# Halo products of a sigmoid-gated pair of units: from three fp32r passes per k-tile to four fp32 column strips

## The edit

The halo of `sig` and `val` now goes the way of the other haloed units: `HALO_PAIRS` also holds their chunks (two pairs each, four visits in all), `halo_rows` makes per chunk and k-tile four fp32 matmuls of 32 stationary columns (`HOf`) and 128 moving ones, each strip one tile of 128 channels, so that the result stands as 4 x 32 partitions by 128 columns. `HOz` and its `hlo` go. `sg` and `vl` of the halo work on 128 x 128 instead of 32 x 512. `gt` turns the halo by two fp32 matmuls of 64 rows against the identity in place of four transposes. `Plan` gets the new costs and needs. The diff, cut:

```diff
 def halo_pairs():
-        if u[0] in ("o1", "gu", "d1"):
+        if u[0] in HALOED:
 TOOK / TOOK_MM:
-'gt': 1.74  'sig': 2.78  'val': 2.78
+'gt': 1.0   'sig': 1.38  'val': 1.38
 Plan.halo_ready:
+        if u[0] in ("sig", "val"):
+            return [("hhi", 4, 2)]
 Plan.token_norm:
-            if (r, i) != (2, 2):
+            if i < 2:
                 self.put("dve", 0.6, "hlo", r, i, after=[("hhi", r, i)])
 Plan.mixers_two:
-            put("act", 0.5, "sg", i, after=[self.done(("sig",))])
-            put("dve", 0.6, "vl", i, after=[self.done(("val",)), ("sg", i)])
-        put("pe", 1.0, "gt", 0, after=[("vl", 0), ("vl", 1), ("hlo", 4, 2)])
+            put("act", 0.5, "sg", i, after=[self.halo_done(("sig",)) if i else self.done(("sig",))])
+            put("dve", 0.6, "vl", i, after=[self.halo_done(("val",)) if i else self.done(("val",)), ("sg", i)])
+        put("pe", 1.0, "gt", 0, after=[("vl", 0), ("vl", 1), ("hhi", 4, 2)])
 program:
-        HOz, HOf = sb("HOz", [P, KT, 2 * HALO], F32R), sb("HOf", [P, KT, HALO])
+        HOf = sb("HOf", [P, KT, HALO])
-        sgm = prod = [sb("sgm_own", [P, HALF]), sb("sgm_halo", [HALO, HALF])]
+        sgm = prod = [sb("sgm_own", [P, HALF]), sb("sgm_halo", [P, P])]
 ACT sg (DVE vl alike):
-                    A(sgm[c][:], PS[0:HALO if c else P, BANK["sig",][c], :], ACT.Sigmoid).then_inc(s["sg"], 1)
+                    A(sgm[c][:], PS[:, BANK["sig",][c], 0:P if c else HALF], ACT.Sigmoid).then_inc(s["sg"], 1)
 DVE hlo:
-                        TTo(HOz[:, :, HALO:], PS[:, 7, 0:KT * HALO].rearrange("p (k t) -> p k t", k=KT),
-                            HOz[:, :, 0:HALO].bitcast(F32), ALU.subtract).then_inc(s["hlo"], 1)
 PE operand_ready:
                 elif u == ("sig",):
                     pe.wait_ge(*at("hlo", 4, m // 2))
-                    pe.wait_ge(*at("hlo", 4, 2))
 PE by_columns:
-                    if u[0] in ("sig", "val"):
-                        high, low = HOz[:, k, 0:HALO], HOz[:, k, HALO:]
-                        sets.append((PS[0:HALO, BANK[u][1], :], ((high, wh), (low, wh), (high, wl))))
...
 PE halo_rows:
+                if u[0] in ("sig", "val"):
+                    for k in (2 * m, 2 * m + 1):
+                        for q in range(4):
+                            at_col = (k - 2 * m) * HALF + q * P
+                            last = mm(PS[32 * q:32 * q + 32, BANK[u][-1], 0:P], HOf[:, k], raw(n)[:, at_col:at_col + P],
+                                      start=k == 0, stop=k == KT - 1)
+                    return last
 PE hm:
+                    elif u[0] in ("sig", "val"):
+                        pe.wait_ge(*at("hhi", 4, 2))
 PE gt:
-                    for q in range(4):
-                        tr(PS[:, 5 + q // 2, (q % 2) * NQ:(q % 2) * NQ + HALO], prod[1][:, q * P:(q + 1) * P], ident[0:HALO, 0:HALO])
+                    for half in range(2):
+                        rows = slice(64 * half, 64 * half + 64)
+                        mm(PS[:, 5 + half, 0:2 * NQ].rearrange("p (g t) -> p g t", g=2)[:, :, 0:HALO], prod[1][rows], ident[rows, rows], start=True, stop=True)
```

More of the change, by code:

```diff
@@ L226 @@
     'K': 1.39, 'V': 1.44, 'd1': 1.38, 'f1': 1.36, 'f2': 1.4, 'gu': 1.38, 'k': 1.38, 'o1': 1.38, 'o2': 1.4, 'q':
-    2.75, 'qb': 2.65, 'sig': 2.78, 'uu': 1.39, 'v': 1.38, 'val': 2.78, 'vv': 1.37, 'z': 2.84}
+    2.75, 'qb': 2.65, 'sig': 1.38, 'uu': 1.39, 'v': 1.38, 'val': 1.38, 'vv': 1.37, 'z': 2.84}
 class Plan:
@@ L263, in products @@
                     if u[0] in ROWS or u[0] in COLS:
-                        us = 12 * 0.213 if u[0] in ("sig", "val") else 6 * 0.213
+                        us = 6 * 0.213
                     else:
@@ L505, in turned @@
         def turned(r, halo=True):
-            return lambda m: [("hlo", r, m // 2)] + [("hlo", r, 2)] * (halo and r == 4)
+            return lambda m: [("hlo", r, m // 2)]
         stream(("o1",), lambda m: [("ol", 7)] if m == 0 else [("alo_", 3)] if m == GH else [])
@@ L551, in mixers_two @@
         e = OWN / 960 + 0.07
-        put("dve", 0.6, "gate_table", 0, after=[("sguload", 0), ("hlo", 2, 2)])
+        put("dve", 0.6, "gate_table", 0, after=[("sguload", 0), ("hlo", 2, 1)])
         put("pe", 0.9, "gbias", 0, after=[("gate_table", 0), ("alo_", 3)])
@@ L565, in mixers_two @@
         put("dve", 0.2, "cadd", 0, after=[("ccopy", 0), ("conv0", DVE_PARTS - 1)])
-        put("pe", 0.2, "cmean", 0, after=[("cadd", 0), ("hlo", 4, 2)])
+        put("pe", 0.2, "cmean", 0, after=[("cadd", 0), ("hhi", 4, 2)])
         put("dve", 0.1, "cneg", 0, after=[("cmean", 0)])
@@ L1022, in _ @@
                         else:
-                            A(HOf[:] if r == 2 else HOz[:, :, 0:HALO], PS[:, 7, 0:KT * HALO].rearrange("p (k t) -> p k t", k=KT), ACT.Copy)\
+                            A(HOf[:], PS[:, 7, 0:KT * HALO].rearrange("p (k t) -> p k t", k=KT), ACT.Copy)\
                                 .then_inc(s["hhi"], 1)
@@ L1184, in _ @@
                 elif name == "sg":
-                    act.wait_ge(*at(*plan.done(("sig",))))
-                    A(sgm[c][:], PS[0:HALO if c else P, BANK["sig",][c], :], ACT.Sigmoid).then_inc(s["sg"], 1)
+                    act.wait_ge(*at(*(plan.halo_done(("sig",)) if c else plan.done(("sig",)))))
+                    A(sgm[c][:], PS[:, BANK["sig",][c], 0:P if c else HALF], ACT.Sigmoid).then_inc(s["sg"], 1)
                 elif name == "gv":
@@ L1276, in _ @@
                         TTo(HOl[:, mine], heads(5 + k), HOh[:, mine].bitcast(F32), ALU.subtract).then_inc(s["hlo"], 1)
-                    else:
-                        TTo(HOz[:, :, HALO:], PS[:, 7, 0:KT * HALO].rearrange("p (k t) -> p k t", k=KT),
-                            HOz[:, :, 0:HALO].bitcast(F32), ALU.subtract).then_inc(s["hlo"], 1)
                 elif name == "rcopy":
@@ L1524, in _ @@
                 elif name == "vl":
-                    dve.wait_ge(*at(*plan.done(("val",))))
+                    dve.wait_ge(*at(*(plan.halo_done(("val",)) if c else plan.done(("val",)))))
                     dve.wait_ge(*at("sg", c))
-                    TTo(prod[c][:], PS[0:HALO if c else P, BANK["val",][c], :], sgm[c][:], ALU.mult).then_inc(s["vl"], 1)
+                    TTo(prod[c][:], PS[:, BANK["val",][c], 0:P if c else HALF], sgm[c][:], ALU.mult).then_inc(s["vl"], 1)
                 elif name == "conv0":
@@ L1633, in bank_free @@
             def bank_free(u):
-                for b in BEFORE[u][:-1] if u[0] in ("o1", "gu", "d1") else BEFORE[u]:
+                for b in BEFORE[u][:-1] if u[0] in HALOED else BEFORE[u]:
                     if b is not None:
@@ L1651, in by_columns @@
                     k, cols = 2 * m + j, slice(j * HALF, (j + 1) * HALF)
-                    sets = [(PS[:, BANK[u][0], :], ((HOh[:, k], wh), (HOl[:, k], wh), (HOh[:, k], wl)))]
-                    if u[0] in ("sig", "val"):
-                        high, low = HOz[:, k, 0:HALO], HOz[:, k, HALO:]
-                        sets.append((PS[0:HALO, BANK[u][1], :], ((high, wh), (low, wh), (high, wl))))
-                    for dst, passes in sets:
-                        for i, (h, w) in enumerate(passes):
-                            last = mm(dst, h, w[:, n % 4, cols], start=k == 0 and i == 0, stop=k == KT - 1 and i == len(passes) - 1)
+                    for i, (h, w) in enumerate(((HOh, wh), (HOl, wh), (HOh, wl))):
+                        last = mm(PS[:, BANK[u][0], :], h[:, k], w[:, n % 4, cols], start=k == 0 and i == 0, stop=k == KT - 1 and i == 2)
                 return last
```

## The computation

```python
h = rms_norm(x, norm1_g[l])
proj = jnp.einsum('bsd,dc->bsc', h, w_in[l])
u_a, v_a = proj[..., :D_A], proj[..., D_A:2 * D_A]
val_b, gate_b = proj[..., 2 * D_A:2 * D_A + D_B], proj[..., 2 * D_A + D_B:]
a_out = spatial_gating(u_a, v_a, ...)
g = val_b * jax.nn.sigmoid(gate_b)
c = causal depthwise convolution of g, 31 taps
b_out = silu(group layer norm(c))
x = x + concatenate([a_out, b_out]) @ w_out[l]
```

## Baseline

| | us |
|---|---|
| median of 3 runs | 857.43 (856.31 to 865.86) |
| the profiled execution | 856.55 |
| its span on the slowest core (core 3), first to last instruction | 854.8 |
| PE busy in the span | 756.0 (88%) |
| DVE busy | 530.2 (62%) |
| ACT busy | 438.7 (51%) |
| POOL busy | 176.2 (21%) |
| DMA, mean rate over the span | 149 GB/s |

### One profiled run, no edit

One profiled execution on the slowest core, in us unless ns is written; L12 is line 12 of the kernel. 1 busy time (PEld: TensorE's weight loads), 2 busy tenths in 40 slices (PEclk: granted clock), 3 DMA queues, 4 the chain that ended last, 5 costly groups with the idle time before them and its releaser, 6 DMA issues.

```text
span 854.8 us, 13408 instructions; the slowest of 8 cores (837.3 to 854.8 us)
## 1 busy us (share of the span) xinstructions
PE 756.0 (88%) x5150; PEld 608.0 (71%) x5150; DVE 530.2 (62%) x933; ACT 438.7 (51%) x674; POOL 176.2 (21%) x238
## 2 busy tenths in 40 slices
PE   0999798999999999989799599979993997798896
PEld 0788576899998879779466476756762696587785
DVE  5557966757564334423434556679866396678885
ACT  6547736444332224313334456567745428577774
POOL 6600163015100001000000199974400000000000
PEclk9899999999899999999789899899996999799998
DMA  8432136033261114355000476547568443669892
GB/s 259 134 122 75 50 108 133 26 106 88 64 162 53 38 35 135 88 184 181 7 1 9 171 263 232 197 157 250 185 229 291 143 152 113 207 219 348 290 341 105
DMA packets 35966, 127.06 MB, mean 149 GB/s; under 512 B 4304, under 2 KB 4960, under 8 KB 35648
## 3 DMA queue, kind: packets, MB, share of 16 engines
q1 hardware_dynamic: 32112, 113.21, 40.3%
q0 software_dynamic: 3792, 13.01, 6.0%
HBM read 121.99 MB, written 4.21 MB: 148 GB/s over the span
## 4 chain that ended last, share of the span: by engine, by line
PE 68%; POOL 8%; DVE 7%; issue 6%; DMA 6%; ACT 4%; SPq 0%; POOLq 0%; ACTq 0%; DVEq 0%
PE PS L1658 13%; PE PS L1644 10%; PE PS L1711 5%; PE PS L1712 5%; PE PS L1713 5%; PE PS L1703 5%; POOL diag L916 4%; PE PS L1600 4%; DMA raw<-in_w 3%; PE PS L1670 2%; PE PS L1958 2%; PE PS L1794 2%; PE PS L1888 2%; PE PS L1984 2%; PE PS L1876 2%
## 5 line engine op out<-in xcount | busy, mean ns | idle before, releaser
L1249 DVE TENSOR_TENSOR wl<-raw,wh 128x1024 fp32r<-128x1024 f32 x206 | 256.9, 1262 | 94.5 <-ACT wh L989 93.1
L989 ACT ACTIVATE wh<-raw 128x1024 fp32r<-128x1024 f32 x206 | 216.0, 1056 | 164.4 <-PE PS L1713 49.4
L1711 PE MATMUL PS<-hh,wh 128*128 128x512 f32 (+2 forms) x288 | 110.8, 385 | 5.3 <-DVE hl L1273 3.3
L1712 PE MATMUL PS<-hl,wh 128*128 128x512 f32 (+2 forms) x288 | 105.6, 367 | 0.0
L1713 PE MATMUL PS<-hh,wl 128*128 128x512 f32 (+2 forms) x288 | 105.4, 366 | 0.0
L1658 PE MATMUL PS<-wh,HOh 128*128 128x512 f32 x184 | 78.2, 425 | 5.1 <-ACT relu L1183 3.4
L1658 PE MATMUL PS<-wh,HOl 128*128 128x512 f32 x184 | 75.6, 411 | 0.0
L1658 PE MATMUL PS<-wl,HOh 128*128 128x512 f32 x184 | 75.4, 410 | 0.0
L1711 PEld LDWEIGHTS PS<-hh,wh 128*128 128x128 f32 x288 | 56.9, 197 | 14.6 <-DVE hl L1273 3.7
L916 POOL TENSOR_SCALAR diag<-ident,par 128x128 f32<-128x128 f32 x74 | 66.0, 908 | 0.0
L1713 PEld LDWEIGHTS PS<-hh,wl 128*128 128x128 f32 x288 | 56.8, 197 | 9.3
(11 more groups left out here) (341 smaller groups left out, 1411.7 us busy)
## 6 DMA issues: line engine op xcount, KB each, us to landing
raw<-in_w SPq DMA_DIRECT2D x206, 512.0 KB, 5.1
wide<-in_wide POOLq DMA_DIRECT2D x5, 512.0 KB, 5.0
X<-in_x SPq DMA_DIRECT2D x8, 256.0 KB, 7.1
X<-in_x SPq DMA_DIRECT2D x2, 1024.0 KB, 10.4
sqw<-in_x POOLq DMA_DIRECT2D x8, 256.0 KB, 3.4
l_s<-LT POOLq DMA_DIRECT2D x2, 1024.0 KB, 6.6
TT<-t_s POOLq DMA_DIRECT2D x8, 256.0 KB, 5.9
t_s<-TT POOLq DMA_DIRECT2D x2, 520.0 KB, 9.2
```

The lines of the kernel that those rows point to most:

```text
L989: A(wh[:, c % 4], raw(c), ACT.Copy).then_inc(s["whi"], 1)
L1249: TTo(wl[:, c % 4], raw(c), wh[:, c % 4].bitcast(F32), ALU.subtract).then_inc(s["wlo"], 1)
L1711: mm(dst, wh[:, c % 4, cut], hh[:, k, cols], start=k == 0, stop=False)
L1712: mm(dst, wh[:, c % 4, cut], hl[:, k, cols], start=False, stop=False)
```

## Measured

The edit saved 1.1% of the run time.

The changed kernel took 849.81 us (median of six runs) against 858.94 us of the kernel before; the ratio, taken without disturbed runs, is 0.989, 95% interval 0.985 to 0.993. A second measurement, for which 0.990 to 0.992 was expected, gave 850.83 against 858.04 us, ratio 0.992 (0.989 to 0.995). The forecast of 849.0 against 856.55 is a ratio of 0.991 and lies in both intervals. The changed kernel is faster by 0.8 to 1.1%; both intervals leave out no change, but not by much. In microseconds the medians differ by 9.1 and by 7.2, too far apart to check a sum of 7.5 made of tenths.

A forecast was written before the change was run, and what follows sets the result against it. PE was taken as the bound from 661 to 717 us; -11.2 + 3.9 - 1.0 + 0.8 = -7.5 us takes the profiled 856.55 to 849.0 us. Own range 846.5 to 851.5, wider range 845.0 to 856.0.

The forecast's parts named there:

- The bound: Sigmoid unit to convolution: PE is busy throughout, so a microsecond taken off PE between 661 and 717 comes off the time.
- Removal and visits: On PE, 48 halo matmuls at 0.234 us go (-11.2 us) and four halo visits come (2 x 1.93 = 3.9 us).
- Weight loads: In the new halo visits: loads stay hidden beside products of 128 columns, so they were counted at no cost.
- the first rival: Four halo visits: bare weight loads make them last twice as long, 7.8 us, giving 852.9 us; chance 0.12.
- The start: Sigmoid unit: PE no longer waits for the halo's low part (`HOz`) on DVE; gain 1.0 us, bounds 0 and 1.0.
- The loads that now wait: Weight loads of the next unit and later wait for halo visits to free raw slots; loss 0.8 us.
- The timetable of the visits: From start at 660.6: sigmoid products to 668.0, its visits to 670.0, value products to 675.6, its visits to 677.5.
- The cover of 2.7 us: Ahead of the value-side unit: its first chunk is ready at 674.8, 2.7 us before PE wants it.
- the second rival: Sigmoid's visits placed behind the value products: load lands late, PE stalls 2.9 us, giving 851.9 us; chance 0.18.
- The loss of 0.8 before the convolution: Convolution starts some 5.9 us after the value unit instead of 5.1, the turned halo's copy standing behind late loads' copies.
- DVE's share: The halo's smaller sigmoid and product on ACT and DVE, which have time: counted 0, within 0.2 us either way.
- The order redrawn elsewhere: Changed costs reorder all engines, costing at 717.20 to 724.57 and the norm before: some 5 us lost, 854; chance 0.09.

The follow-up runs named there:

- e9: Kernel before the change without the sigmoid and value units' three halo passes, nothing in their place: stretch from turning of normed rows to `o2` 56.90 us, 10.2 shorter.
- e1: Changed kernel with every product of the four new halo visits made twice: stretch from turning to `o2` 62.91 us, 3.5 to 3.6 more.
- e3: Changed kernel with 64 moving columns in place of 128 in the new halo visits: two visits 1.10 us (1.95 before), stretch from turning to `o2` 58.81 us.
- e7: Changed kernel with the `HOz` operation and its wait put back, other orders kept: turning to `sig` 3.98 us against 2.89, stretch to `o2` 60.77 us.
- e6: Changed kernel with `sig`'s visits moved behind `val`'s products: stretch from turning to `o2` 66.07 us, 6.6 to 6.7 more; whole time 860.31 us.
- e2: Changed kernel with all four tiles of a visit in one strip: two visits 7.17 us, stretch from turning to `o2` 69.56 us, whole time 865.24 us.
- e5: Changed kernel with all four visits right behind `sig`'s first chunk: stretch from turning to `o2` 59.61 us, nothing gained.
- e8: Changed kernel with each unit's visits behind the second of its four chunks: ratio to the kernel before 0.993, stretch from turning to `o2` 59.90 us.

## Looking back

### Why the prediction was right, and where it was wrong

**The bound: right.** PE ends this stage. It lost 7.1 to 7.3 us between `sig` and T, and the convolution starts 7.7 to 7.8 us earlier, counted from the turning.

**Removal and visits: right in their sum.** Forecast -11.2 + 3.9 = -7.3, measured -7.1 to -7.3. The parts: removal -10.7 between `sig` and T (e9); of the missing 0.5 some 0.2 is e9's own wait for `wl` at T, and the stay at the lower clock differs between cores by more than the rest. Visits +3.6 to 3.9 (e1, and 2 x 1.95 by the timeline). The switches between 128 and 32 stationary columns that went with the halo products gave nothing on top, as the forecast had it from its rows; the new steps between products and strips cost 0.1 us each, which it had at nothing.

**Weight loads: right, by a wide margin.** Four weight loads of 110 ns each lie beside a round of 0.12 us, and of 0.07 in e3; the first rival, 852.9, was not seen. Part 3 of "TensorE: Matmul & The Clock Gate" in the Trainium skill lets a load run beside matmuls only where its row group differs. In the visits all strips use all 128 rows, so the measurement decides against that sentence here.

**The start: right.** 1.0 forecast, 1.09 measured (e7).

**The loads that now wait: the step that failed.** The timetable of the visits was met within 0.3 us after the start, but "a load alone lands in 3.5 us, and a burst brings 512 KB every 1.25 us" gave the first load of a burst the time of a load alone. SP sends the four loads of `vv` within 1.4 us on core 6, and there the first takes 5.8 us to land (4.3 to 5.9 over the cores). ACT took them up at 676.12, 677.83, 679.73 and 681.03, 1.3 to 1.9 us apart, and the first came some 2.4 us later than in the timetable, counted from the start of `sig`. The cover of 2.7 us was 0.2. No run separates what the four loads cost each other from what other cores' loads cost them. The same mis-sizing is one part of why the second rival was too cheap, 2.9 us forecast and 6.6 to 6.7 measured (e6): the wait ahead of T was 4.2 in place of 2.9, and the later waits and the fall of the clock, the rest, were not in it at all. That the forecast held is owed to the place of the visits and to luck: on core 6 it had 0.2 us to spare.

**The loss of 0.8 before the convolution: near in size, partly by luck.** It came to 0.5 to 0.6 on the mean. On cores 0, 3, 5 and 7 it is 0.1, the slow first product behind the strips, as on every core of e2 (5.24 to 5.25). The other four lose 0.7 to 1.8 to late loads: the second chunk of `vv`, and the copy of `gv` behind the load of `uu`. The forecast had two copies on ACT ahead of `gv` and the first load at T + 2.5. The new list has one copy there (`gv` at 683.97 stands right behind the `wh` of 683.00), and its load lands at T + 4.3 on core 6: two errors that nearly cancel. Loads that come early don't shorten the mean (e5, e8: 0.7 to 0.8 on every core), and 0.6 is lost with no load held at all (e9). In these three orders no visit stands between `val`'s last product and `vv`, and DVE's list with `vl` and `wl` comes late instead. The forecast had called DVE's share nothing, as it has "time". That holds for the order it forecast, by the four cores with 0.1, and not for these.

**The order redrawn elsewhere: not seen.** Ahead of the sigmoid unit the written lists of all engines are the same in both kernels; behind it only the four visits, `hlo` and a few places next to them differ (on DVE `vl` and the first `conv0` move ahead of a `wl`, on ACT `gv` ahead of a `wh`), and convolution to `o2` is 33.6 to 33.7 us in both.

The sum therefore came out as -7.6 to -7.7 for -7.5. The removal was 0.5 short; the loss of the loads, 0.2 to 0.3 smaller than forecast, the visits, up to 0.3 cheaper, and the start, 0.1 better, made up for it. One step's margin was wrong by 2.5 us without showing in the time. No order of the visits that I tried beats the changed kernel.

### What to carry to other kernels

Products with few stationary columns belong side by side in column strips, on the raw fp32 weights if need be: here 32 columns in four strips took 1.95 us for what three fp32r passes did in 24 x 0.234 = 5.6. A consumer that reads a buffer once more also holds its next load, so its place in the order can be worth more than its own time (6.6 us here for a shift by one unit); size the load's landing from the loads that leave with it, not from its best case (5.8 us here, not 3.5). When the bounding engine is cut short, add up the in-order lists that feed it (copy, subtraction and the small operations between them), as an average busy share of half does not show that an operand comes 0.5 us late.

### What the runs showed of the hardware

The clock's rise comes at no fixed time after the work begins. PE was idle for 11.33 us ahead of the turning on core 6, then ran without a gap; the granted clock was at the 1.2 GHz level for the first 3.15 us of `sig` and then at 2.4, where core 3 before took 3.93. Over the eight cores and the two executions of the changed kernel it was 2.9 to 5.8 us, with the same instructions ahead. In e6 it fell again, in or soon behind waits of 3.6 to 5.3 us with PE idle, on seven of eight cores. A product takes 3.93 / 9 = 0.44 us at the lower level and 0.23 at the higher, so nearly half of that time is lost, which is most of the scatter of 1 to 2 us that the stretch shows between cores: with half of it taken off, the kernel before has 64.9 to 65.1 us on all eight cores, e5 57.2 to 57.3 and e9 54.6 to 54.8. After the change the loads put some scatter back (56.8 to 58.7).

The convolution's price of 0.112 us for an fp32 instruction of 128 columns holds for 32 stationary columns in one strip too (e2), so a strip left alone saves nothing: all of the factor 7.17 / 1.95 = 3.7 comes from four of them at once.
